# Opening of a hybrid short-convolution / RG-LRU block on eight cores: unscaled transposes, scaling in place, one chunked projection for two tiles, casts issued at once

## The chip, the cores and the metric

The kernel runs as one program on all 8 cores of one Trainium2 chip; cores 0 to 3 are one die, cores 4 to 7 the other. Each core works on two of the 16 sequences and never talks to another core. The metric is the device time in microseconds of the slowest core.

## The reference, cut to what matters

```python
c_act = jax.nn.silu(c)
mod = c_act @ w_ada + b_ada                        # (B, 3D)
shift, scale, gate = jnp.split(mod, 3, axis=-1)
h = _rmsnorm(x, g_norm) * (1.0 + scale[:, None, :]) + shift[:, None, :]
z = h @ w_in                                       # 1024 -> 8704 columns
sc_b, sc_c, sc_v, sc_g, rg_v, rg_g, m_a, m_b = jnp.split(z, split_idx, axis=-1)
u = _causal_dwconv(sc_c * sc_v, sc_conv_w, sc_conv_b)
y_a = (sc_b * u * jax.nn.silu(sc_g)) @ sc_w_out
v = _causal_dwconv(rg_v, rg_conv_w, rg_conv_b)
y_b = (_rg_lru(v, ...) * jax.nn.silu(rg_g)) @ rg_w_out
merged = sigmoid(m_a + b_merge[0]) * y_a + sigmoid(m_b + b_merge[1]) * y_b
x = _rmsnorm(x + gate[:, None, :] * (merged @ w_out), g_final)
```

x is (16, 2048, 1024) in float32. Scale and shift depend on the sequence and the channel, not on the frame.

## The kernel before, in words

A core's 4096 rows of x are eight tiles of 512 frames (tiles 0 to 3 are its first sequence). A tile is loaded as four blocks of 128 rows, squared and summed on ScalarE (L935), scaled to unit rms on VectorE into bf16 (L1132), and transposed so that channels lie on partitions (hT, 8 groups of 128 channels by 512 frames). TensorE then multiplies hT with pieces of w_in, 8 matmuls of 128x128 by 128x512 for each group of 128 output columns.

**Items.** `program()` lists the order of TensorE's work as items. `P` is a block of x; `ADA q` is a quarter of the adaLN product, which gives scale and shift for channel groups 2q and 2q+1 (32 matmuls with two columns, L780); `T i q` transposes groups 2q and 2q+1 of tile i; `A i j` and `B i j` are the four projections of conv piece j (zc, zv, then zg, zb), `R` those of the recurrence, `G` its block-diagonal gates (L846, L855), `Z` and `Y` the merge gates and output products, `O` the last product. `K 0 q` is a quarter of A and B of tile 0 and piece 0: the 2 of 8 matmuls of each group that need only channel groups 2q and 2q+1. In this table "piece A0" is the weights of conv piece 0, "piece A3" those of conv piece 3, and so on. Tiles 0 and 1 are worked side by side, so each weight piece is used by both (`OPEN`: A0 B0 for tile 0, a0 b0 for tile 1, then piece A1, ...). The other tiles follow one after the other.

**Scale and shift.** Before, for tiles 0 and 1 (L951 on ScalarE, L1152 on VectorE), the read of the transposed PSUM result applies scale and shift at once; it therefore waits for the sums of `ADA q` (`ada_prm`), and the two PSUM rows `pst` are used by one transpose item after the other.

**Weights.** Each piece is read from HBM as float32 (2 MB) and cast to bf16 by the DMA itself; these casts are issued by GpSimd (POOL queue, L1525) in program order between GpSimd's own work. There are eight places for pieces: ring0 to ring3 and ring4 (later also buffers), and the still unused prg_s, merged_s and rowsb_s. When a piece is used the first time it is also saved as bf16 to DRAM (`wsc<-...`, L1590, on SyncE's queue), and a place can be filled again only when TensorE is done with it and its save has landed. Later tiles reload from there. x of tile 0 goes to xb_s (blocks 0 to 2) and sgb_s (block 3); x of tile 1 goes to wout_s (four blocks, L1627), and its normalised form lies in merged_s.

**Order on the engines.** Each engine is in order. For ScalarE, VectorE, GpSimd and SyncE the order is a long string of letters (`ORDERS`), one letter per piece of work, which `in_turn` walks through. Before, the first cast waits until block 2 of x has landed:

```python
            if m == 0:
                w.wait_ge(*x_sem(("P", 0, 2)))
```

## Time and profile before

| | |
|---|---|
| three runs, slowest core | 1462.49, 1463.49, 1467.53 us (median 1463.49) |
| span of the profiled execution, slowest core (core 4) | 1452.3 us |
| median of the runs less that span | 11.2 us |
| spans of the eight cores | 1443.3 to 1452.3 us |
| TensorE busy (core 4) | 1391.3 us, 96% of the span |
| VectorE, ScalarE, GpSimd busy | 1007.6, 864.0, 386.2 us |
| DMA | 259.58 MB, mean 179 GB/s |

The profiled execution's own device time is not among the three runs; what lies around its span is taken as the 11.2 us by which the median of the three exceeds it. "Busy" is the time in which an engine executes; TensorE has 61 us in which it does not. An idle stretch is given with what ended it, for instance a DMA's landing. Times count from the start of the span of core 4 unless a core is named.

### The profile page before, as it was taken

How to read it: one execution, taken by the hardware profiler on the slowest of the kernel's cores; microseconds unless marked ns; L12 is line 12 of the kernel's file. 1: busy time of each engine (PE TensorE's matmuls, PEld its weight loads, DVE VectorE, ACT ScalarE, POOL GpSimd, SP SyncE). 2: the span in 40 equal slices, each digit the busy share in tenths (PEclk: the TensorE clock that was granted, in tenths of full speed). 3: DMA queues.
4: the chain of work that ended last, by engine and by line, in shares of the span. 5: the costliest groups of instructions: out<-in, count | busy, mean ns of one | idle time of the engine just before them, and what ended most of it. 6: DMA issues, size and time to landing. Idle time of an engine off the chain costs nothing.

```text
span 1452.3 us, 23616 instructions; the slowest of 8 cores (1443.3 to 1452.3 us)
## 1 busy us (share of the span) xinstructions
PE 1391.3 (96%) x6544; PEld 631.1 (43%) x6544; DVE 1007.6 (69%) x1477; ACT 864.0 (59%) x1290; POOL 386.2 (27%) x615
## 2 busy tenths in 40 slices
...
GB/s 204 169 197 237 216 196 199 201 224 202 204 137 217 174 158 214 167 229 206 122 151 195 207 189 147 140 212 206 152 149 176 204 207 150 149 118 176 211 63 73
DMA packets 70903, 259.58 MB, mean 179 GB/s; under 512 B 30068, under 2 KB 30196, under 8 KB 50680
## 3 DMA queue, kind: packets, MB, share of 16 engines
...
q14 instruction: 71, 0.58, 0.1%
HBM read 244.68 MB, written 39.33 MB: 196 GB/s over the span
## 4 chain that ended last, share of the span: by engine, by line
PE 87%; DMA 6%; DVE 3%; issue 2%; ACT 1%; POOL 1%; DVEq 0%; POOLq 0%; ACTq 0%; SPq 0%
PE bank L770 59%; PE bank L875 9%; PE bank L889 7%; PE bank L869 7%; DMA prg_s<-wall 2%; PE bank L855 2%; PE bank L846 2%; DMA wsc<-ring_s 1%; DMA ring_s<-wm 1%; PE bank L818 1%; DMA xb_s<-x 1%; DVE vbuf_s L1209 1%; DMA ring_s<-wsc 0%; DVE gx_s L1264 0%; DVE gx_s L1247 0%
## 5 line engine op out<-in xcount | busy, mean ns | idle before, releaser
L770 PE MATMUL bank<-hT_s,ring_s 128*128 128x512 bf16 x3984 | 880.3, 380 | 4.0 <-DMA ring_s<-wm 3.0
L770 PEld LDWEIGHTS bank<-hT_s,ring_s 128*128 128x128 bf16 x3984 | 389.5, 98 | 476.6 <-issue 8.4
L1209 DVE SCALAR_TENSOR_TENSOR vbuf_s<-rbuf_s,cst_s,vbuf_s 128x512 f32<-128x512 f32 x240 | 192.9, 804 | 81.2 <-ACT rbuf_s L983 63.8
L875 PE MATMUL bank<-prg_s,ring_s 128*128 128x512 bf16 x610 | 141.6, 379 | 0.0
L1447 POOL TENSOR_TENSOR merged_s<-ubuf_s,gbuf_s 128x512 bf16<-128x512 f32 x56 | 82.0, 1465 | 181.4 <-DVE gbuf_s L1293 166.7
L960 ACT ACTIVATE pbuf_s<-bank 128x512 f32<-128x512 f32 x64 | 37.9, 593 | 136.2 <-PE bank L770 135.0
L997 ACT ACTIVATE vbuf_s<-bank,cst_s 128x512 f32<-128x512 f32 x80 | 62.0, 775 | 84.7 <-PE bank L770 81.2
L1264 DVE TENSOR_TENSOR_SCAN gx_s<-gx_s,hst_s 128x512 f32<-128x512 f32 x80 | 102.8, 1293 | 0.2
L869 PE MATMUL bank<-pa_s,ring_s 128*128 128x512 bf16 x432 | 102.1, 379 | 0.0
L889 PE MATMUL bank<-wout_s,merged_s 128*128 128x512 bf16 x448 | 100.6, 379 | 0.0
L1073 ACT ACTIVATE ubuf_s<-bank,prm_s 128x512 f32<-128x512 f32 x64 | 44.0, 687 | 88.5 <-PE bank L770 88.4
L1285 DVE SCALAR_TENSOR_TENSOR ubuf_s<-ubuf_s,bank 128x512 f32<-128x512 f32 x64 | 43.7, 683 | 68.8 <-PE bank L869 68.2
L875 PEld LDWEIGHTS bank<-prg_s,ring_s 128*128 128x128 bf16 x610 | 59.6, 98 | 72.0
L1247 DVE SCALAR_TENSOR_TENSOR gx_s<-gx_s,vbuf_s 128x512 f32<-128x512 f32 x80 | 64.4, 811 | 26.5 <-ACT gx_s L1043 26.3
L1254 DVE TENSOR_TENSOR gx_s<-gx_s 128x512 f32<-128x512 f32 x80 | 67.5, 875 | 19.6 <-ACT gx_s L1066 19.2
L1025 ACT ACTIVATE vb_s<-vbuf_s 128x512 bf16<-128x512 f32 x80 | 50.2, 628 | 43.5 <-DVE vbuf_s L1209 42.0
L1293 DVE SCALAR_TENSOR_TENSOR gbuf_s<-gbuf_s,bank 128x512 f32<-128x512 f32 x64 | 43.8, 684 | 41.1 <-PE bank L875 40.9
L1169 DVE SCALAR_TENSOR_TENSOR ubuf_s<-pbuf_s,prm_s,ubuf_s 128x512 f32<-128x512 f32 x64 | 49.6, 775 | 31.9 <-ACT ubuf_s L967 20.4
L1434 POOL COPY hst_s<-gx_s 128x1 f32<-128x1 f32 x80 | 38.7, 485 | 123.3 <-DVE gx_s L1264 122.1
L1160 DVE TENSOR_TENSOR pbuf_s<-bank,pbuf_s 128x512 f32<-128x512 f32 x64 | 44.0, 687 | 37.9 <-PE bank L770 33.5
L1034 ACT ACTIVATE gx_s<-bank,prm_s 128x512 f32<-128x512 f32 x80 | 54.9, 686 | 21.8 <-PE bank L855 18.9
L889 PEld LDWEIGHTS bank<-wout_s,merged_s 128*128 128x128 bf16 x448 | 43.8, 98 | 52.9
...
## 6 DMA issues: line engine op xcount, KB each, us to landing
ring_s<-wsc SPq DMA_DIRECT2D x83, 1024.0 KB, 6.1
...
xb_s<-x SPq DMA_DIRECT2D x59, 512.0 KB, 5.7
out<-vbuf_s SPq DMA_DIRECT2D x22, 512.0 KB, 7.1
ring_s<-wall POOLq DMA_DIRECT2D x8, 1024.0 KB, 37.4
wsc<-ring_s SPq DMA_DIRECT2D x8, 1024.0 KB, 19.0
...
```

The lines of the kernel that those rows point to most:

```text
L770: ins = e.matmul(bk[:, :], lhsT=ws[:, o:o + 128], rhs=hT[i % 2][:, kc, :], start=(kc == 0), stop=(kc == 7))
L869: ins = e.matmul(bk[:, :], lhsT=ws[:, o:o + 128], rhs=pa_of(i)[:, kc, :], start=(kc == 0), stop=(kc == 7))
L875: ins = e.matmul(bk[:, :], lhsT=ws[:, o:o + 128], rhs=prg[:, i % 2, kc, :], start=(kc == 0), stop=(kc == NRC - 1))
L889: ins = e.matmul(bk[:, :], lhsT=merged_of(i)[:, kc, s * 128:(s + 1) * 128], rhs=wout[:, kc, hh * 512:(hh + 1) * 512], start=(kc == 0), sto ...
L997: e.activation(out=vbuf[:, n % 4, :], in_=bank_of("rv", n)[:, :], func=AF.Identity, scale=cst[:, C_RGW + 4 * j + 3:C_RGW + 4 * j + 4], bia ...
L1025: e.activation(out=vb[n % 4][:], in_=vbuf[:, n % 4, :], func=AF.Copy).then_inc(sems["vb_copy"], 1)
L1034: e.activation(out=trb[n % NG], in_=bank_of("gr", n)[:, :], func=AF.Tanh, scale=0.5, bias=par(Q_RBA + j)).then_inc(sems["tr_tanh"], 1)
L1209: e.scalar_tensor_tensor(out=v_, in0=rb_[:, t:t + TT], scalar=cst[:, C_RGW + 4 * j + t:C_RGW + 4 * j + t + 1], in1=v_, op0=ALU.mult, op1=A ...
L1247: e.scalar_tensor_tensor(out=tib[n % NG], in0=tib[n % NG], scalar=1.0, in1=vbuf[:, n % 4, :], op0=ALU.add, op1=ALU.mult).then_inc(sems["ti ...
L1254: e.tensor_tensor(out=tib[n % NG], in0=tib[n % NG], in1=trb[n % NG], op=ALU.mult).then_inc(sems["ti_root"], 1)
L1264: e.tensor_tensor_scan(out=trb[n % NG], data0=ab[n % NG], data1=tib[n % NG], initial=hst[:, j:j + 1], op0=ALU.mult, op1=ALU.add).then_inc( ...
L1447: e.tensor_tensor(out=merged_of(i)[:, j, :], in0=ubuf[u][:], in1=gbuf[u][:], op=ALU.add).then_inc(sems["merge"], 1)
```

## The change

1. x of tiles 0 and 1 is transposed unscaled, each item into a PSUM bank of its own (8 transposes, 128x1024 bf16), copied to hT by one instruction (ScalarE for even q, VectorE for odd q), and then scaled and shifted in place by VectorE, two 128x512 instructions for each tile and q (`hT_fit`, 16 in all), once `ADA q` is summed.
2. `K` exists for tile 1 as well (zc, zv, zg; its zb follows as a whole). The order of TensorE's items in the opening is new.
3. The four ADA items share one bank. `pst` is gone and its PSUM bank joins the rotation (NBK 7 to 8).
4. The first cast waits for nothing. x of tile 1 is issued after x of tile 0 and the constants, and only once the first w_ada piece has landed.
5. The four order strings are new over their whole length, and so are the places of a few pieces (piece R1 goes to merged_s and piece A3 to ring2, before the other way round).

```diff
 def program():
     p = [("P", t, s) for t in range(2) for s in range(4)]
-    p += [("ADA", 0, 0), ("T", 0, 0), ("ADA", 0, 1), ("T", 0, 1), ("T", 1, 0), ("T", 1, 1), ("ADA", 0, 2), ("T", 0, 2), ("T", 1, 2)]
-    p += [("K", 0, 0), ("K", 0, 1), ("K", 0, 2), ("T", 0, 3), ("T", 1, 3), ("ADA", 0, 3), ("K", 0, 3)]
+    p += [("T", 0, 0), ("T", 0, 1), ("T", 0, 2), ("T", 0, 3), ("ADA", 0, 0), ("ADA", 0, 1), ("T", 1, 0), ("T", 1, 1), 
+          ("T", 1, 2), ("T", 1, 3), ("ADA", 0, 2), ("K", 0, 0), ("K", 0, 1), ("K", 1, 0), ("ADA", 0, 3), ("K", 1, 1), 
+          ("K", 0, 2), ("K", 1, 2), ("K", 0, 3), ("K", 1, 3)]
...
         def chunk(it):
-            q = it[2]
+            _, i, q = it
             ws = weights(it)
-            have_hT(0, q)
-            for c, kind in enumerate(("zc", "zv", "zg", "zb")):
-                bk = fresh(kind, 0) if q == 0 else bank_of(kind, 0)
+            have_hT(i, q)
+            for c, kind in enumerate(("zc", "zv", "zg", "zb")[:4 - i]):
+                bk = fresh(kind, i) if q == 0 else bank_of(kind, i)
...
+        def hT_fit(it):
+            _, i, q = it
             w.wait_ge("ada_prm", q + 1)
-            w.wait_ge("tr", tev[it][0])
-            src = bank_of("tr1", n_of[it])[:, 0:TT // 2].bitcast(BF16)
-            e.tensor_scalar(out=hT[i % 2][:, kc, :], in0=src, scalar1=par(Q_G + 8 * b + kc), scalar2=par(Q_SH + 8 * b + kc), op0=ALU.mult,
-                            op1=ALU.add).then_inc(sems["hT_dve"], 1)
+            w.wait_ge("hT_act", tev[("T", i, q)][1])
+            w.wait_ge("hT_dve", tev[("T", i, q)][2])
+            for kc in (2 * q, 2 * q + 1):
+                ins = e.tensor_scalar(out=hT[i][:, kc, :], in0=hT[i][:, kc, :], scalar1=par(Q_G + kc), scalar2=par(Q_SH + kc), op0=ALU.mult, op1=ALU.add)
+            ins.then_inc(sems["hT_fit"], 1)
...
-            if m == 0:
-                w.wait_ge(*x_sem(("P", 0, 2)))
...
-        def load_x1():
-
-            for s in range(4):
-                e.dma_start(out=x1f[:, s * D:s * D + D], in_=x_d[TT + s * 128:TT + s * 128 + 128, :]).then_inc(sems[f"d_x1_{s}"], 16)
+        def load_x1(it):
+            s = it[2]
+            w.wait_ge(*pl.landed[("ada", 0, 0)])
+            e.dma_start(out=x1f[:, s * D:s * D + D], in_=x_d[TT + s * 128:TT + s * 128 + 128, :]).then_inc(sems[f"d_x1_{s}"], 16)
```

TensorE at the start of the program, before. L780 is `ADA`, L805 is `T` (sgb_s holds tile 0, merged_s tile 1), L818 is `K`:

```order
L780 MATMUL bank0<-slb_s,ring0_s 128x2 x32
L805 MATMUL pst<-ident_s,sgb_s 128x128 x4
L805 MATMUL bank1<-ident_s,sgb_s 128x128 x4
L780 MATMUL bank2<-slb_s,ring1_s 128x2 x32
...
L780 MATMUL bank6<-slb_s,ring2_s 128x2 x32
L805 MATMUL pst<-ident_s,sgb_s 128x128 x4
L805 MATMUL bank0<-ident_s,sgb_s 128x128 x4
L805 MATMUL pst<-ident_s,merged_s 128x128 x4
L805 MATMUL bank1<-ident_s,merged_s 128x128 x4
L818 MATMUL bank2<-hT0_s,prg_s 128x512 x2
```

The same place now, down to the first product of tile 1 (L795 is `ADA`, L809 is `T`, L820 is `K`):

```order
L809 MATMUL bank3<-ident_s,sgb_s 128x128 x8
L795 MATMUL bank4<-slb_s,ring0_s 128x2 x32
L795 MATMUL bank4<-slb_s,ring1_s 128x2 x32
L809 MATMUL bank5<-ident_s,merged_s 128x128 x8
L809 MATMUL bank6<-ident_s,merged_s 128x128 x8
L809 MATMUL bank7<-ident_s,merged_s 128x128 x8
L809 MATMUL bank0<-ident_s,merged_s 128x128 x8
L795 MATMUL bank4<-slb_s,ring2_s 128x2 x32
L820 MATMUL bank1<-hT0_s,prg_s 128x512 x2
L820 MATMUL bank2<-hT0_s,prg_s 128x512 x2
```

All transposes of tile 0 moved ahead of the first `ADA`, and all four transpose items of tile 1 (before: three, and the fourth behind `K 0 2`) now stand between the second `ADA` and the first `K`.

SyncE's queue at the start, before, and under it now (`xb`, `sgb_s`: tile 0; `wout_s`: tile 1):

```order
L1572 DMA xb2_s<-x 128x1024
L1630 DMA cst_s<-cst 128x168
L1631 DMA ctt_s<-ct 128x16
L1627 DMA wout_s<-x 128x1024 x4
L1572 DMA sgb_s<-x 128x1024
```

```order
L1578 DMA xb2_s<-x 128x1024
L1578 DMA sgb_s<-x 128x1024
L1636 DMA cst_s<-cst 128x168
L1637 DMA ctt_s<-ct 128x16
L1633 DMA wout_s<-x 128x1024 x4
```

Block 3 of tile 0 moved from the last place to the fourth. GpSimd's queue at the start, before and now (L1397 and L1405 are the reciprocal roots for the rms):

```order
L1397 TENSOR_TENSOR stat_s<-stat_s,mhalf_s 128x1 x2
L1525 DMA ring0_s<-wada 128x2x2048
L1525 DMA ring1_s<-wada 128x2x2048
L1525 DMA ring2_s<-wada 128x2x2048
L1525 DMA prg_s<-wall 128x2x2048
L1397 TENSOR_TENSOR stat_s<-stat_s,mhalf_s 128x1
```

```order
L1531 DMA ring0_s<-wada 128x2x2048
L1543 MEMSET vbuf_s 128x128
...
L1531 DMA ring1_s<-wada 128x2x2048
L1531 DMA ring2_s<-wada 128x2x2048
L1531 DMA prg_s<-wall 128x2x2048
L1531 DMA ring3_s<-wada 128x2x2048
L1531 DMA rowsb_s<-wall 128x2x2048
```

Six casts now stand ahead of the first reciprocal root, which before came ahead of all of them.

## Rows read from the trace of the kernel before

**Rows 1.** Cores: time from first to last instruction, and granted clock.

```profile
core 0: 1451.4 us, clock 0.994
core 4: 1452.3 us, clock 0.992
```

**Rows 2.** Stages of core 4: busy us, instructions, clock, DMA share, GB/s.

```profile
60.00:100.00 40.00, 40.00 (x183) 17.90 (x182) 23.23 (x35) 11.97 (x19) 12.78 (x24) 0.98 1.02 201
100.00:150.00 50.00, 44.45 (x197) 19.50 (x196) 38.01 (x51) 29.58 (x45) 19.39 (x33) 0.93 1.01 220
...
55.00:60.00 5.00, 2.75 (x22) 1.25 (x19) 1.78 (x7) 2.60 (x4) 1.43 (x2) 0.80 1.00 161
```

**Rows 3.** TensorE in order of time: start, us, [idle before, what ended it].

```profile
30.70 0.58 PE L805 MATMUL pst<-ident_s,sgb_s 128*128 128x128 bf16 x4 [2.86 <-DVE sgb_s L1132]
...
45.60 8.09 PE L818 MATMUL bank<-hT_s,prg_s 128*128 128x512 bf16 x24 [2.44 <-DMA prg_s<-wall]
...
53.97 0.61 PE L805 MATMUL bank<-ident_s,merged_s 128*128 128x128 bf16 x8
54.41 0.94 PE L780 MATMUL bank<-slb_s,ring_s 128*128 128x2 bf16 x32
57.60 3.20 PE L818 MATMUL bank<-hT_s,prg_s 128*128 128x512 bf16 x8 [2.25 <-ACT hT_s L951]
...
67.96 13.98 PE L770 MATMUL bank<-hT_s,rowsb_s 128*128 128x512 bf16 x64
...
110.27 3.62 PE L770 MATMUL bank<-hT_s,merged_s 128*128 128x512 bf16 x16
...
142.31 1.01 PE L855 MATMUL bank<-cmb_s,wg_s 128*128 128x512 bf16 x2 [5.55 <-DVE cmb_s L1235]
```

**Rows 4.** The same on core 0, at its wait of the same place.

```profile
138.48 0.59 PE L855 MATMUL bank<-cmb_s,wg_s 128*128 128x512 bf16 x2 [1.75 <-DVE cmb_s L1235]
```

**Rows 5.** DMA issues: start on the issuing engine, us to issue.

```profile
3.91 2.69 SPq L1627 DMA_DIRECT2D wout_s<-x  x4
6.64 0.44 SPq L1572 DMA_DIRECT2D sgb_s<-x  x1
...
10.89 2.41 POOL L1525 DMA_DIRECT2D ring_s<-wada  x3
13.30 0.72 POOL L1525 DMA_DIRECT2D prg_s<-wall  x1
...
55.13 0.71 POOL L1525 DMA_DIRECT2D merged_s<-wall  x1 [13.57 <-PE bank L805]
```

**Rows 6.** DMA issues in narrow windows: KB, us from issue to landing.

```profile
wout_s<-x SPq DMA_DIRECT2D x1, 512.0 KB, 14.8
sgb_s<-x SPq DMA_DIRECT2D x1, 512.0 KB, 19.9
prg_s<-wall POOLq DMA_DIRECT2D x1, 1024.0 KB, 32.0
merged_s<-wall POOLq DMA_DIRECT2D x1, 1024.0 KB, 50.2
```

**Rows 7.** DMA queues, packets, MB, share; 2:5, 10.9:14, 16:20 (two), 28:40 us.

```profile
q1 hardware_dynamic: 179, 0.67, 83.5%
...
q1 hardware_dynamic: 275, 1.01, 107.4%
...
q0 software_dynamic: 105, 0.43, 69.4%
q1 hardware_dynamic: 118, 0.42, 38.8%
...
q0 software_dynamic: 515, 1.98, 100.8%
```

**Rows 8.** GpSimd and VectorE in order of time, around a save's landing.

```profile
119.46 0.77 POOL L1525 DMA_DIRECT2D ring_s<-wall  x1 [5.81 <-DMA wsc<-ring_s]
...
121.29 0.75 DVE L1169 SCALAR_TENSOR_TENSOR ubuf_s<-pbuf_s,prm_s,ubuf_s 128x512 f32<-128x512 f32 x1 [2.63 <-POOL ubuf_s L1491]
```

More of the change, by code:

```diff
@@ L25 @@
 LATE_SAVES = 3
+WG_AT = ("R", 0, 1)
 V_POOL = ()
@@ L29 @@
 PRG_POOL = (2,)
-NBK = 7
+NBK = 8
 NXB = 3
@@ L292, in group @@
             nonlocal nb, t
+            if 0 < seen.get("ada", 0) and self.adas < 4 and nb % NBK == self.bank[("ada", 0)]:
+                nb += 1
             k = nb % NBK
@@ L445, in put @@
             w[engine].setdefault(letter, []).append(arg)
-        for engine, letters in (("ACT", "234"), ("DVE", "245"), ("POOL", "1"), ("SP", "c1")):
+        for engine, letters in (("ACT", "234"), ("DVE", "245"), ("POOL", "1"), ("SP", "c")):
             for letter in letters:
@@ L451, in list_words @@
             if k == "P":
-                put("SP", "x", it) if i != 1 else None
+                put("SP", "x" if i != 1 else "1", it)
                 put("ACT", "x", it)
@@ L458, in list_words @@
                 put("DVE", "d", j)
+            elif k == "K":
+                put("DVE", "f", it)
             elif k == "T":
@@ L461, in list_words @@
                     put("SP", "t", i)
-                put("ACT", "h", it, 0)
-                put(*(("DVE", "h", it) if i < 2 and it != ("T", 1, 3) else ("ACT", "h", it, 1)))
+                if i < 2:
+                    put(*(("DVE", "h", it) if j % 2 else ("ACT", "h", it, 0)))
+                else:
+                    put("ACT", "h", it, 0)
+                    put("ACT", "h", it, 1)
             elif k == "A":
@@ L758, in have_hT @@
         def have_hT(i, q=3):
-            _, a, d = tev[("T", i, q)]
-            w.wait_ge("hT_act", a)
-            w.wait_ge("hT_dve", d)
+            if i < 2:
+                w.wait_ge("hT_fit", n_of[("K", i, q)] + 1)
+            else:
+                w.wait_ge("hT_act", tev[("T", i, q)][1])
         def z_group(it, kind, m, off, stride):
@@ L822, in conv_in @@
         def conv_in(it):
-            if it != ("A", 0, 0):
+            if it[1:] not in ((0, 0), (1, 0)):
                 z_group(it, "zc", n_of[it], 0, 512)
@@ L827, in conv_gate @@
         def conv_gate(it):
+            if it[1:] not in ((0, 0), (1, 0)):
+                z_group(it, "zg", n_of[it], 256, 512)
             if it != ("B", 0, 0):
-                z_group(it, "zg", n_of[it], 256, 512)
                 z_group(it, "zb", n_of[it], 384, 512)
```

157 lines of the change are left out of this document (75 added, 82 removed).

## The prediction, made before the changed kernel ran

> **What bounds the kernel now.** I read the stages first: from 60 to 100 us TensorE has no idle at all, from 100 to 150 it is busy 44.45 of 50 [rows 2]. So the kernel is TensorE's own work, plus the time before it runs without a break, plus one hole of 5.55 us at 142 us [rows 3]. An edit of the opening is worth what it moves in TensorE's schedule, provided the next resource keeps up. That resource is the DMA: its share is 1.00 to 1.02 in the stages from 55 to 150 us [rows 2]. Then the timeline of TensorE. Its first 512-wide product starts at 45.60 and waits for piece A0, which was issued at 13.30 and needed 32.0 us [rows 3, 5, 6]. Piece A0 is used up at 67.96, where piece A1 begins [rows 3]. Between lie 22.4 us for 64 products that take 13.98 us when undisturbed, as the 64 of piece A1 do [rows 3]. The other 8.4 us are: 2.9 because the first 24 took 8.09 instead of 5.2 (their clock had not risen after an idle stretch), 2.25 of waiting for scale and shift of the last quarter, 1.5 because the next 8 took 3.20 instead of 1.7 (granted clock 0.80 there), and 1.8 for transposes and the last ADA [rows 2, 3].
>
> **The parts of the change and their price.**
>
> *Casts at once.* A cast's first packet comes late: with the first issued at 10.89, the software queue has none from 10.9 to 14 [rows 5, 7]. Issued at about 1 us, casts so begin near 5 us instead of near 15. The bytes up to piece A0 stay the same: 4.19 MB of x and four pieces. x alone runs at 1.01 MB in 3.1 us, a piece (1.05 MB) at the cast rate of 1.98 MB in 12 us takes 6.4 us [rows 7]; together 12.9 + 25.4 us, from 2 us on, gives 40.3 for piece A0 as the lower bound, and 45.3 as before is the upper one [rows 5, 6]. I take 43. Six issues of 0.7 to 0.8 us each [rows 5] now stand ahead of GpSimd's first reciprocal root, but they are over by about 7 us, before it had work.
>
> *x now shares turns with the casts.* From 16 to 20 us both queues are busy, and each moves about as many packets (118 and 105), x 0.42 MB in 4 us [rows 7]. So a block of x (0.52 MB) costs 1.6 us alone and 5.0 us beside casts. Before, only the last blocks met the casts: the fourth block of tile 1 was issued at about 6 us and needed 14.8, so it landed near 20.7, block 3 of tile 0 at 6.64 + 19.9 = 26.5, 5.9 us later [rows 5, 6]. Now everything after 5 us meets them. By then 0.67 MB has moved [rows 7]; 3.52 MB are left, at 0.105 MB per us 33.5 us, so x of tile 1 is complete at 38.5, and I add 1 us because the last block before took 5.9 us and not 5.0: 39.5. The ends: 15.8 if x kept its rate alone, 44.6 if all 6.7 blocks take 5.9 us. I stay near the shared rows. x of tile 0 is complete near 20, well before anyone needs its product.
>
> *New order on TensorE.* The four transpose items of tile 1 stand ahead of the third ADA and of the first K, and TensorE is in order. From the last block's landing (26.5) to the transposes that waited for it (30.70) it took 4.2 us [rows 3, 6]; I take 4.0, for VectorE came from the sums of an ADA then. Four items are 32 transposes: 2.4 us at 8 in 0.61, 4.6 us at 4 in 0.58 [rows 3]; I take 3.0. The ADA takes 0.94 [rows 3]. The first K then starts at 39.5 + 4.0 + 3.0 + 0.9 = **47.4**, 1.8 us later than before, and piece A0 (43) no longer decides.
>
> *What stands behind it is shorter.* The 64 products take 13.98 us, the last ADA 0.94. Its piece was there without a wait at 54.41 before [rows 3]; now it is issued 10 us earlier and wanted after 22 products, at 52 or 53: no wait. K 1 1, K 0 2 and K 1 2 (20 products, 4.4 us) stand behind it and cover the sums and the scaling of the last quarter, which before left 2.25 us idle and a lower clock. If that cover failed, the price would be those 2.25 + 1.5 us again. The clock of the first products is the open term: 0 or the 2.9 us as before; transposes and an ADA run just ahead now and before there was an idle stretch of 2.44 us [rows 3], so I take half, 1.4. Piece A0 is used up at 47.4 + 14.0 + 0.9 + 1.4 = **63.7** instead of 67.96: **4.3 us gained**.
>
> The Trainium skill (TensorE: Matmul & The Clock Gate, What's actually happening) says that the throttled state is the default and that activity releases it. The trace agrees as far as it goes: after idle 24 products took 8.09 us, later 64 took 13.98 [rows 3]. By that rule the transposes and the ADA would have released the clock and the open term would be 0, which makes the sum 1.4 us shorter; by the row of the first K it would be 2.9.
>
> *VectorE and ScalarE.* Seven scaling reads on VectorE and nine on ScalarE become eight copies and 16 in-place instructions. A 512-wide VectorE instruction takes at most 0.75 us [rows 8], so the 16 are at most 12 us, spread over 25 to 55 us; from 55 to 60 VectorE was busy 1.78 of 5 [rows 2]. They hide behind the landings of the ADA pieces. The extra bank removes no wait, since TensorE waits for no bank in these rows.
>
> *Does the gain survive?* The tightest piece is A3: issued at 55.1, 50.2 us to landing, so 105.3; its first product is at 110.27 [rows 3, 5, 6]. 5.0 us of slack take a shift of 4.3. Saves are issued earlier by the same 4.3 us and take a third of the DMA, some 1.4 us of delay for the casts, and the earlier start gives up to 2 back. So no new wait of more than 1 us.
>
> *The hole at 142 us.* It comes from GpSimd's queue: a cast waits 5.81 us for a save of the place's old piece, the tap product behind it is late, VectorE idles 2.63 us for it [rows 8], and then its backlog keeps TensorE's gate products waiting. Saves land earlier by 4.3 us or more now, as does all else, so the hole shrinks only where the save was late by itself. Core 0 has 1.75 us there instead of 5.55 and still ends only 0.9 us earlier [rows 1, 4], so on the slowest core no more than that 0.9 can be gained. I take 0.9.
>
> **Sum.** 4.3 + 0.9 = 5.2 us. Against the profiled execution: span 1452.3 to 1447.1, plus the 11.2 us by which the median of the runs exceeds that span: **1458.3 us**. The new order strings elsewhere hold the same work; TensorE has next to no idle there to win, and I give them 0, with 2 us either way.
>
> **The rivals.** A difference under 0.3%, 4.4 us, can hardly be told from no change here.
>
> *A, x of tile 1 does not gate.* If its turns are better and it lands by 35, the first K starts with piece A0 at 43, and A0 is used up at 59.3, 8.7 us gained. Slack of 5.0 us at piece A3 plus the 2 us of the earlier start caps this at about 7, plus 0.9: 1455.6. For it: the two queues move more than one alone, and the casts' early start is real. Against it: 118 to 105 packets.
>
> *B, the gain is eaten.* x of tile 1 lands at 42 to 44, or piece A3 comes as much later as the earlier saves push it. Each us beyond 39.5 costs one. 1 to 3 us remain: 1461.5. For it: the upper cadence of 5.9 us gives 44.6. Against: the DMA as a whole cannot be slower than before.
>
> *C, slower.* The same gate, priced to its end: break-even is a landing at 39.5 + 4.3 = 43.8, and slower by more than 0.3% begins at 48.2. With 50 us, the first K starts at 57.9, A0 is used up at 74.2, and the time is 1463.5 + 6.2 = 1469.7. For it: x of tile 1 is issued only when the first w_ada piece has landed, stands behind x of tile 0 and the constants, and meets casts all the way; before, this tile was complete at about 20.7. Against: it needs x to get clearly less than every second turn.
>
> *D, the change doesn't do what it says:* the first K still waits 2 us or more for the last ADA because the shared bank or VectorE's order holds it; then 2.25 + 1.5 us come back and 1462 remains. It is counted with B.
>
> **How the numbers follow.** Forecast 0.40, A 0.17, B with D 0.28, C 0.15. The forecast's own range, with 37.5 to 41.5 for x and 0 to 2.9 for the clock, is 1455 to 1461.5. The range for 8 in 10 takes in A's bound with 2 us of new order and the mild half of C: 1452 to 1466. Faster by over 0.3% means under 1459.1: A, three quarters of the forecast and a little of B, 0.49. Slower means over 1467.9: most of C, and a new wait made by the order strings, 0.13. Within: 0.38.
>
> **What would show it.** In the profile after: the first software packets near 5 us; the last block of tile 1 landing near 39.5; TensorE idle before the transposes of merged_s, ended by VectorE's normalisation of merged_s; the first L820 row near 47.4 without a wait for prg_s; no idle before the K items behind the last ADA; the first product from rowsb_s near 63.7; no wait over 1 us for piece A3. The prediction is wrong if x of tile 1 lands before 35 or after 44, if a wait for a cast appears between 90 and 130 us, or if the hole at 142 us grows or the order strings open one elsewhere.

## The result

| | before | after |
|---|---|---|
| median, slowest core | 1465.11 us (7 runs) | 1477.17 us (7 runs) |
| lowest | 1461.1 us | 1469.11 us |
| ratio after / before | | **1.0073, 95% interval 1.0048 to 1.0097** |
| span of the slowest core, profiled | 1452.3 us (core 4) | 1469.5 us (core 3) |
| TensorE busy on it | 1391.3 us | 1393.6 us |

The medians include disturbed executions, the ratio does not. The change makes the kernel slower by 0.7%, some 10.7 us; 1458.3 had been predicted, 5.2 us faster. TensorE's busy time has grown by 2.3 us only between these two cores (by 6.8 us on core 3 itself, 1386.8 us before), so most of the rest is waiting.

**The profile after.** The cores, to be set beside [rows 1] (span, granted clock). They lie 15 us apart now, 9 before: the longest have the lowest clock, and as will be seen both go with waits that only some cores have.

```profile
core 1: 1454.3 us, clock 0.991
core 3: 1469.5 us, clock 0.982
core 4: 1463.8 us, clock 0.985
```

The stages of core 3, columns as in [rows 2]. From 60 to 100 us TensorE has no idle in either kernel, and from 100 to 150 us it is even busier, 47.78 us. The loss is not there.

```profile
60.00:100.00 40.00, 40.00 (x187) 18.10 (x186) 25.83 (x40) 12.46 (x20) 14.97 (x27) 1.00 1.02 200
100.00:150.00 50.00, 47.78 (x223) 21.53 (x221) 41.09 (x56) 33.65 (x52) 20.79 (x34) 1.00 1.00 229
```

TensorE's opening on core 3 (start, us, [idle before, what ended it]), which answers to [rows 3]. L809 is a transpose, L795 an ADA, L820 the K items, L785 ordinary projections.

```profile
30.37 0.94 PE L795 MATMUL bank<-slb_s,ring_s 128*128 128x2 bf16 x32 [1.20 <-DVE ss_s L1139]
48.89 3.54 PE L809 MATMUL bank<-ident_s,merged_s 128*128 128x128 bf16 x32 [17.59 <-DVE merged_s L1134]
...
53.07 4.91 PE L820 MATMUL bank<-hT_s,prg_s 128*128 128x512 bf16 x22
...
58.62 7.50 PE L820 MATMUL bank<-hT_s,prg_s 128*128 128x512 bf16 x34
...
67.68 2.54 PE L785 MATMUL bank<-hT_s,rowsb_s 128*128 128x512 bf16 x11
```

TensorE stands still for 17.59 us until tile 1 is normalised, the first K starts at 53.07, and piece A0 is used up at 67.68. Before, that was 67.17 on this same core and 67.96 on core 4 [rows 3]: the opening has gained nothing. Core by core the step to piece A1 moved by -0.5 to +1.6 us.

The same view of core 3 far behind the opening, where from 470 to 600 us core 3 of the kernel before waits once, 0.36 us for hT_s at 494 us:

```profile
502.99 3.61 PE L785 MATMUL bank<-hT_s,ring_s 128*128 128x512 bf16 x16 [1.11 <-DVE gbuf_s L1187]
...
511.20 3.61 PE L785 MATMUL bank<-hT_s,ring_s 128*128 128x512 bf16 x16 [0.28 <-ACT gx_s L1036]
...
532.31 2.32 PE L878 MATMUL bank<-prg_s,ring_s 128*128 128x512 bf16 x10 [1.96 <-POOL prg_s L1477]
...
550.92 0.59 PE L849 MATMUL bank<-vb_s,wg_s 128*128 128x512 bf16 x2 [1.18 <-DVE ring_s L1317]
...
572.78 6.14 PE L785 MATMUL bank<-hT_s,ring_s 128*128 128x512 bf16 x16 [5.72 <-DMA ring_s<-wsc]
```

Here is the loss. The first three waits stand on all eight cores alike, with one more of 0.4 to 1.2 us for sgb_s at 494 to 499 us on seven of them. The last one, for the reload of a weight piece, is 1.9, 5.7, 4.1 and 5.5 us on cores 0, 3, 4 and 7 and absent on the others; it costs more than itself, as the 16 matmuls behind it take 6.14 us in place of 3.61 (granted clock 0.50 from 572 to 576 us, the lower of the two levels, 1.2 GHz). Behind 600 us TensorE waits nowhere.

The products of prg (L878, L875 before) serve as milestones, core by core:

```profile
408.45 2.32 PE L878 MATMUL bank<-prg_s,ring_s 128*128 128x512 bf16 x10
```

From this one to that of 532.31 TensorE takes 123.9 us on each of the eight cores, and 119.4 us on each of the eight before: 4.5 us. From there to the fourth one behind it, it takes 65.0 us on core 3, 59.0, 62.7 and 64.2 on cores 0, 4 and 7, and 55.2 to 55.4 on the other four; before, 55.2 to 57.1. From there to the last one it takes 844 us in both. So the slowest cores, core 3 after and core 4 before, compare like this: 3.2 us ahead of 408.45 (before, 405.22), 4.5 us up to 532.31, 8.9 us behind it (65.0 against 56.1) and 0.6 us at the end make the 17.2 us between the spans. The first 3.2 us are not explained. At that milestone the cores lie anywhere from 397 to 405 us before, 403 to 409 after and 398 to 405 in e1 below, and part of the difference is the wait for a late weight piece at 304 to 311 us, which both kernels have (1.3 to 5.5 us before, 0.2 to 5.5 after).

### The profile page after: what moved, and what is told of

It is laid out like the page before. It is cut to its first block, busy times and chain, and to the rows that moved or that the text cites. A ratio compares the mean times of both kernels' runs of the same rounds, so it can differ in the third digit from the quotient of the medians.

```text
span 1469.5 us, 23623 instructions; the slowest of 8 cores (1454.3 to 1469.5 us)
## 1 busy us (share of the span) xinstructions
PE 1393.6 (95%) x6544; PEld 632.6 (43%) x6544; DVE 1015.5 (69%) x1490; ACT 857.9 (58%) x1285; POOL 372.4 (25%) x615
## 3 DMA queue, kind: packets, MB, share of 16 engines
q0 software_dynamic: 8416, 32.25, 14.6%
## 4 chain that ended last, share of the span: by engine, by line
PE 78%; DVE 7%; DMA 7%; issue 4%; POOL 1%; ACT 1%; DVEq 0%; SPq 0%; POOLq 0%; ACTq 0%
PE bank L785 52%; PE bank L878 9%; PE bank L872 7%; PE bank L892 6%; DVE vbuf_s L1217 2%; PE bank L858 2%; PE bank L849 2%; DMA wout_s<-x 2%; DMA wsc<-ring_s 1%; DMA ring_s<-wm 1%; DMA ring_s<-wada 1%; DVE gx_s L1272 1%; DMA out<-ring_s 1%; PE bank L820 1%; DVE ubuf_s L1177 1%
## 5 line engine op out<-in xcount | busy, mean ns | idle before, releaser
L785 PE MATMUL bank<-hT_s,ring_s 128*128 128x512 bf16 x4048 | 902.0, 382 | 13.6 <-DMA ring_s<-wsc 6.6
L785 PEld LDWEIGHTS bank<-hT_s,ring_s 128*128 128x128 bf16 x4048 | 397.6, 98 | 499.3 <-issue 36.0
L1217 DVE SCALAR_TENSOR_TENSOR vbuf_s<-rbuf_s,cst_s,vbuf_s 128x512 f32<-128x512 f32 x240 | 189.2, 788 | 81.0 <-ACT vbuf_s L999 36.0
L878 PE MATMUL bank<-prg_s,ring_s 128*128 128x512 bf16 x610 | 142.0, 380 | 2.0 <-POOL prg_s L1477 2.0
L878 PEld LDWEIGHTS bank<-prg_s,ring_s 128*128 128x128 bf16 x610 | 59.7, 98 | 74.5 <-issue 4.0
L1177 DVE SCALAR_TENSOR_TENSOR ubuf_s<-pbuf_s,prm_s,ubuf_s 128x512 f32<-128x512 f32 x64 | 51.2, 800 | 49.5 <-ACT ubuf_s L969 27.6
L1255 DVE SCALAR_TENSOR_TENSOR gx_s<-gx_s,vbuf_s 128x512 f32<-128x512 f32 x80 | 60.3, 755 | 35.3 <-ACT gx_s L1045 35.2
L985 ACT ACTIVATE rbuf_s<-bank 128x512 f32<-128x512 f32 x80 | 47.4, 592 | 49.6 <-PE bank L785 49.4
L1301 DVE SCALAR_TENSOR_TENSOR gbuf_s<-gbuf_s,bank 128x512 f32<-128x512 f32 x64 | 43.8, 684 | 40.6 <-PE bank L878 39.4
L1168 DVE TENSOR_TENSOR pbuf_s<-bank,pbuf_s 128x512 f32<-128x512 f32 x64 | 43.9, 686 | 37.3 <-PE bank L785 33.5
L892 PEld LDWEIGHTS bank<-wout_s,merged_s 128*128 128x128 bf16 x448 | 43.9, 98 | 52.8
```

The lines of the kernel that those rows point to most:

```text
L785: ins = e.matmul(bk[:, :], lhsT=ws[:, o:o + 128], rhs=hT[i % 2][:, kc, :], start=(kc == 0), stop=(kc == 7))
L878: ins = e.matmul(bk[:, :], lhsT=ws[:, o:o + 128], rhs=prg[:, i % 2, kc, :], start=(kc == 0), stop=(kc == NRC - 1))
L892: ins = e.matmul(bk[:, :], lhsT=merged_of(i)[:, kc, s * 128:(s + 1) * 128], rhs=wout[:, kc, hh * 512:(hh + 1) * 512], start=(kc == 0), sto ...
L1177: e.scalar_tensor_tensor(out=ub[:], in0=pb[:, 1:1 + TT], scalar=par(Q_SCW + 3 * j + 1), in1=ub[:], op0=ALU.mult, op1=ALU.add).then_inc(sem ...
L1217: e.scalar_tensor_tensor(out=v_, in0=rb_[:, t:t + TT], scalar=cst[:, C_RGW + 4 * j + t:C_RGW + 4 * j + t + 1], in1=v_, op0=ALU.mult, op1=A ...
L1255: e.scalar_tensor_tensor(out=tib[n % NG], in0=tib[n % NG], scalar=1.0, in1=vbuf[:, n % 4, :], op0=ALU.add, op1=ALU.mult).then_inc(sems["ti ...
```

## Where x of tile 1 lost its time

DMA issues in narrow windows, us from issue to landing: the last block of tile 1 and the constants, after (core 3); then the constants before (core 4).

```profile
wout_s<-x SPq DMA_DIRECT2D x1, 512.0 KB, 24.8
cst_s<-cst SPq DMA_DIRECT2D x1, 84.0 KB, 19.3
ctt_s<-ct SPq DMA_DIRECT2D x1, 8.0 KB, 21.9
```

```profile
cst_s<-cst SPq DMA_DIRECT2D x1, 84.0 KB, 7.6
```

x of tile 0 was complete at 18.9 us, as predicted (20). Then the queue carried 92 KB of constants until 25.8, and the four blocks of tile 1 landed at 30.6, 35.1, 41.3 and 45.7, one in 5.0 us. The constants are few bytes and many packets. The queues of core 3 from 18 to 30 us:

```profile
DMA packets 818, 2.27 MB, mean 189 GB/s; under 512 B 194, under 2 KB 279, under 8 KB 818
...
q0 software_dynamic: 411, 1.61, 80.4%
q1 hardware_dynamic: 407, 0.67, 21.1%
```

411 packets of casts against 407 of the other queue: turn for turn, however small the packet. 279 packets are under 2 KB; the casts' are 3.9 KB on average, so these 279 are put down to the other queue, and each cost a turn in which a cast moves about 4 KB. Before, the constants ran without casts beside them, 7.6 us from issue to landing. So a shared queue has to be priced in packets. The prediction did so for x and left the constants out of its sum.

## The experiments

All ratios are to the kernel before, in the same session on the same chip. Two places were in question: the opening, and the strings of `ORDERS` behind it. First the two were parted.

**e1.** The changed kernel; the strings behind the opening are those of before.

```diff
 "DVE": "10xnxnxn4xn25hhdfxnxndfxnxnhffhdffdffpgpugbub"
-       "pgubpugbvsvsccpugbpugbivscvscpiugb..."
+       "pgubpgubvsvsccpgubpgubivscvspciugb..."
```

> The changed kernel, but behind the opening (from the third and fourth conv piece's work on) the four order strings are those of before. Theory (the loss comes from the new order strings behind the opening, the opening itself is worth nothing): TensorE's waits near 500, 530 and 570 us go, the wait at 310 us is 3 us again, time 1463 to 1467 beside about 1465 of before. Rival (the new opening, the eight-bank rotation or the other places of pieces R1 and A3 cause the loss): 1473 or more, with those waits still there.

Measured: **1.0011** (0.9995 to 1.0027). The new opening by itself is worth nothing that can be told. At 490 to 600 us core 3 has this:

```profile
498.51 7.07 PE L785 MATMUL bank<-hT_s,ring_s 128*128 128x512 bf16 x32 [0.63 <-ACT hT_s L953]
...
555.36 3.61 PE L785 MATMUL bank<-hT_s,ring_s 128*128 128x512 bf16 x16 [1.00 <-DMA ring_s<-wsc]
```

The four waits are gone and the reload costs 1.0 us. x of tile 1 still landed at 44.9 to 47.5 on the eight cores.

**e2.** The reverse: the opening of before, the new strings behind it.

```diff
 "DVE": "01xnxn4x2n5dxnxxhnxnxndnhhhdhhdhpgupbgub"
-       "pgubpgubvsvsccpgubpgubivscvspciugb..."
+       "pgubpugbvsvsccpugbpugbivscvscpiugb..."
```

> The kernel before, but behind the opening the four order strings are those of the changed kernel; opening, banks (seven) and places are those of before. Theory: the waits near 500, 530 and 570 us appear here too, time 1472 to 1477. Rival: about 1465, since strings alone do nothing.

Measured: **1.0086** (1.0068 to 1.0104), the whole loss. With the strings came new waits of 1.2 and 1.2 us at 493 and 505 us, reload waits of 4.0, 3.9, 3.2 and 1.8 us on cores 4, 7, 1 and 2, and, on all eight cores, a wait of 2.9 to 3.2 us for ubuf_s at 219 to 226 us, which before does not have.

**e3 and e4, the opening with three of its edits taken back.** The casts wait for block 2 of x again, x of tile 1 is asked for at once, and GpSimd makes its constants first; the transposes, the scaling in place and the chunks of piece A0 stay. e3 has the new strings, e4 the old ones.

```diff
+            if m == 0:
+                w.wait_ge(*x_sem(("P", 0, 2)))
...
-            w.wait_ge(*pl.landed[("ada", 0, 0)])
...
-"POOL": "w1wwwwwhrrxxxxw..."
+"POOL": "1hrrwwwwwwxxxxw..."
```

> The changed kernel, but the first cast waits again for block 2 of x, and x of tile 1 waits for nothing; GpSimd's constants and halo copies stand ahead of the casts. Theory (x of tile 1 gates the first conv products because it shares turns with the casts): x of tile 1 lands near 21 us instead of 45.7, the first K starts with piece A0 near 46 instead of 53, the first product from rowsb_s comes near 61 instead of 67.7, and the time falls by 6 to 7 us against the changed kernel, to about 1469. Rival (piece A0 or the scaling is the gate, x is hidden): first K not before 50, time unchanged near 1475.

> Both edits together: cast gate as before and order strings of before behind the opening. Theory: gains add, 1457 to 1460, faster than before by 5 to 7 us. Rival (the DMA takes the gain back at the pieces wanted from 100 to 130 us): new waits for casts there, 1463 to 1466.

Measured: e3 **1.0039** (1.0024 to 1.0054), e4 **0.9977** (0.9963 to 0.9990). e4 is faster than both kernels, and e4 against e1 is 0.34% by the opening alone. TensorE of core 3 in e4:

```profile
45.56 7.57 PE L820 MATMUL bank<-hT_s,prg_s 128*128 128x512 bf16 x22 [3.49 <-DMA prg_s<-wall]
...
62.83 12.47 PE L785 MATMUL bank<-hT_s,rowsb_s 128*128 128x512 bf16 x57
```

x of tile 1 is there at 24 to 26 us, and piece A0 alone decides, at 43.9 to 46.0. It is used up at 60.6 to 63.2, which is 3 to 7 us ahead of before, core by core (5.5 on average): the gain that had been predicted, and by another way. The measured time falls by 3.4 us of it. The pieces behind it are now waited for, 3.22 us on core 3 at 108.68 us, and the spans are 3.1 to 13.7 us shorter on seven cores and 3.9 longer on core 3.

**e5.** e1, with x of tile 1 asked for at once and the casts too.

```diff
-            w.wait_ge(*pl.landed[("ada", 0, 0)])
```

> e1 (changed opening, order strings of before behind it), but x of tile 1 waits for no w_ada piece; the casts are still issued at once. In the changed kernel the last block of tile 1 landed at 45.7 us and not at 39.5. Theory (the SyncE wait for the first w_ada piece, which lands at 19 us, adds the missing us, the shared turns do the rest): last block near 41 to 42, first K near 49 to 50, first product from rowsb_s 3 to 4 us earlier than in e1, ratio to before 0.997 to 0.999. Rival (turns alone set it, the wait is hidden): last block at 45 or later, ratio as e1, 1.001.

Measured: **0.9994** (0.9979 to 1.0009). The issues come at 3.92 to 5.97 us in place of 19.10 to 20.87, and the last block lands no sooner, 46.6 on core 3. Us from issue to landing:

```profile
wout_s<-x SPq DMA_DIRECT2D x1, 512.0 KB, 40.6
```

So SyncE's wait was not what held x back; with the casts issued at once, the turns were.

**e16.** e1 with the casts' gate back and nothing else.

```diff
+            if m == 0:
+                w.wait_ge(*x_sem(("P", 0, 2)))
```

> The new opening with old orders, and one thing back: the casts wait for block 2 of x of tile 0. x of tile 1 still waits for the first w_ada piece, GpSimd still asks for w pieces ahead of its constants. If the casts' gate is what gains (x blocks land before the casts take turns), x of tile 1 lands before 40 us and the ratio is 0.997 to 0.999, as with all three parts back (0.9977). If x of tile 1 has to be asked for at once as well, it lands at 40 or later and the ratio is 1.000 to 1.002.

Measured: **1.0003** (0.9989 to 1.0016). x of tile 1 now waits for a w_ada piece that itself starts late, and its last block lands at 44.4 to 50.8 us. Neither of the two edits does it by itself: x of tile 1 asked for early (e5) gives nothing, nor do the casts behind x of tile 0 (e16), and with both, e4, there is a gain. The third edit in e4, GpSimd's constants ahead of its casts, was not tried apart.

**Which part of the strings.** e6 has the new strings for tiles 0 and 1 alone, e7 for tile 2 alone, both on e1. e8 has VectorE's and GpSimd's new strings over the whole length and the others' old ones.

```diff
 "DVE" of e7, tile 2:
-  "vsttcvsttOcx...zsvpgcOuibxNsvpncgubivsmmpzzguibvspccgubivsmmpzczguib...zsztttvcvOsyNYc"
+  "vstctvstctOx...vspczguxObinNvspcugbivsmmpzcugbizvscpugbivsmmpczugbz...zzttcctOvsyNY"
```

> e1, but with the new order strings from behind the opening up to the start of tile 2's recurrence; from there those of before. Theory (the loss sits in tile 2, between 480 and 575 us): TensorE gains the small waits near 220 us (1 to 2 us) and none near 500 to 575; ratio to before 1.001 to 1.003. Rival (the loss grows from the first tiles' order, by loads that get late): waits at 570 us as in the changed kernel, ratio 1.006 or more.

> e1, but with the new order strings for tile 2 alone, from the start of its recurrence to that of tile 3. Theory: the waits of 1.2, 1.1, 0.3 and 2.0 us near 490 to 530 and a late reload near 570 come back, ratio to before 1.004 to 1.008. Rival: no such waits, ratio 1.001.

> e1, but VectorE's and GpSimd's strings are the new ones over the whole length, ScalarE's and SyncE's behind the opening those of before. Theory (TensorE's waits near 500 and 530 us end with VectorE's and GpSimd's instructions, so these two strings make them): ratio to before 1.005 to 1.009. Rival (ScalarE's or SyncE's string is late and the others only pass it on): ratio 1.001 to 1.003.

Measured: e6 **1.0007** (0.9992 to 1.0021), e7 **1.0048** (1.0030 to 1.0066), e8 **1.0069** (1.0047 to 1.0091). e6 has new waits of 1.5 to 2.4 us at 220 us on all eight cores, yet its time is not longer by what can be told. e7 has all of the waits of after at 494 to 532 us, and e8 has those for sgb_s, gbuf_s and prg_s, and one more of 1.6 us for hT_s: the new strings of VectorE and GpSimd suffice to make them.

What VectorE does around the first of them can be read from the traces. Core 3 after:

```profile
476.70 0.75 DVE L1177 SCALAR_TENSOR_TENSOR ubuf_s<-pbuf_s,prm_s,ubuf_s 128x512 f32<-128x512 f32 x1 [1.05 <-POOL ubuf_s L1499]
...
488.33 1.81 DVE L1177 SCALAR_TENSOR_TENSOR ubuf_s<-pbuf_s,prm_s,ubuf_s 128x512 f32<-128x512 f32 x1 [0.68 <-POOL ubuf_s L1499]
...
492.11 1.27 DVE L1272 TENSOR_TENSOR_SCAN gx_s<-gx_s,hst_s 128x512 f32<-128x512 f32 x1
493.30 1.69 DVE L1255 SCALAR_TENSOR_TENSOR gx_s<-gx_s,vbuf_s 128x512 f32<-128x512 f32 x1
494.92 3.47 DVE L1217 SCALAR_TENSOR_TENSOR vbuf_s<-rbuf_s,cst_s,vbuf_s 128x512 f32<-128x512 f32 x3
498.31 0.68 DVE L1248 SCALAR_TENSOR_TENSOR sgb_s<-sgb_s,bank 128x512 f32<-128x512 f32 x1
```

and the same piece of the kernel before:

```profile
473.24 1.27 DVE L1264 TENSOR_TENSOR_SCAN gx_s<-gx_s,hst_s 128x512 f32<-128x512 f32 x1
...
475.13 1.67 DVE L1169 SCALAR_TENSOR_TENSOR ubuf_s<-pbuf_s,prm_s,ubuf_s 128x512 f32<-128x512 f32 x1
...
479.88 3.26 DVE L1209 SCALAR_TENSOR_TENSOR vbuf_s<-rbuf_s,cst_s,vbuf_s 128x512 f32<-128x512 f32 x3
483.06 0.68 DVE L1240 SCALAR_TENSOR_TENSOR sgb_s<-sgb_s,bank 128x512 f32<-128x512 f32 x1
```

TensorE's gate product of this piece is at 483.84 before and at 496.28 after. The read that gives a bank back (sgb_s) starts 0.8 us ahead of it before and 2.0 us behind it after. Both strings have the same operations ahead of this piece's taps (L1217, L1209 before), in another order (`zczguib` before, `czugbzi` after; z is a scan, u the two operations on ubuf_s, of which L1177, L1169 before, is the first). Before, two scans stand ahead of u, and the trace shows no idle of VectorE from 449 to 480 us. After, one of them stands behind u, and from 473 to 489 us VectorE idles 2.5 us, of which 1.05 and 0.68 are for the ubuf_s that GpSimd makes. That is nearly the 2.8 us by which the read is late. So what seems to be lost is cover: in the old order other work fills the time until GpSimd's result is there. This is a reading of two traces; which of the moves does it was not tested.

**e9, e10, e11: VectorE's order put back in parts of tile 2.** e9: at 480 to 510 us; e10: at 512 to 530 us; e11: VectorE, GpSimd and ScalarE over both. e12 is e11 with the opening of e3.

```diff
 "DVE" of e9:
-  "vspczguxObinNvspcugbivsmmpzcugbizvscpugbivsmmpczugb"
+  "zsvpgcOuibxNsvpncgubivsmmpzzguibvspccgubivsmmpzczguib"
 "DVE" of e10:
-  "gbiimzsvsvtmmzzttcctOvsyNY"
+  "bmgziistvmmzsztttvcvOsyNYc"
```

> The changed kernel with VectorE's old order put back in one stretch of tile 2 alone, 53 steps of its string around 480 to 510 us (the scan and the multiplies of one piece again behind the gate of the next, where the new order has them ahead of its taps). Theory (VectorE gives the banks back late there): the waits of 1.2 us for sgb and 1.1 us for gbuf at 497 and 503 us go from every core, the one of 2.0 us for prg at 532 stays, and the ratio to the kernel before falls from 1.007 to about 1.0055. Rival (the waits come from GpSimd or ScalarE, whose order stays): the waits stay and the ratio stays at 1.007.

> The changed kernel with VectorE's old order put back in the other stretch of tile 2 alone, 26 steps around 512 to 530 us (the last scans ahead of the taps of the next recurrence and ahead of the additions of the output). Theory: the last scan is late in the new order, so GpSimd's product prg is late and TensorE waits 2.0 us for it at 532 us; with the old order that wait goes, the additions and the store behind them come earlier by some us, and with them the reload for which TensorE of the slowest cores waits up to 5.7 us at 570. Ratio about 1.003 to 1.005. Rival (the late reload has a cause of its own): only the 2.0 us go, ratio about 1.006.

> The changed kernel with the old orders of VectorE, GpSimd and ScalarE put back in tile 2 from its second third on (480 to 535 us), everything else as changed. Theory (this stretch holds the loss): the ratio falls from 1.007 to that of the kernel with new orders in tiles 0 and 1 alone, 1.0007, at most 1.002. Rival (small delays all along the new orders add up): not below 1.004.

> As the one before, with the opening in which the casts wait for block 2 of x again, x of tile 1 is asked for at once and GpSimd makes its constants first. If the two effects add, as they did with the old orders everywhere (0.9977), the ratio is 0.997 to 0.999. If the new orders of tiles 0 and 1 give back what the opening gains (the waits for casts at 104 and 128 us), it is 1.000 to 1.002.

Measured: e9 **1.0109** (1.0096 to 1.0123), e10 **1.0084** (1.0071 to 1.0096), e11 **1.0078** (1.0064 to 1.0092), e12 **1.0039** (1.0026 to 1.0052). Every one missed its number: none recovers anything. The waits they aimed at do go (e9 and e11 have none at 494 to 503 us), but new ones come ahead of them, and as a late TensorE gives VectorE time to catch up, their going proves little. Core 3 of e11, SyncE's issues and then TensorE:

```profile
447.55 0.33 SPq L1578 DMA_DIRECT2D xb_s<-x  x1
447.97 0.38 SPq L1588 DMA_DIRECT2D ring_s<-wsc  x1
```

```profile
457.08 3.15 PE L785 MATMUL bank<-hT_s,ring_s 128*128 128x512 bf16 x7 [5.70 <-DMA ring_s<-wsc]
```

In SyncE's new string a load of x stands ahead of this reload, where before the reload came first. The buffer of x is set free by engines that now ran in the old order, the reload stood behind the wait for it, and TensorE waited 3.4 to 6.5 us for it on the eight cores (0 to 0.9 in after). In e9, with VectorE's order alone put back, it was 5.4 to 8.3 us at the same place. In e10 GpSimd was left in the new order, and its late product prg costs 4.2 us at 528 in place of 2.0. So the strings of four engines are one schedule: a part put back on one of them does not tell what that part costs.

**e13, e14, e15.** e13: the old strings of all four engines for tile 2, up to about 525 us. e14: old strings up to there and new ones behind. e15: e10 with GpSimd's old order there as well.

```diff
 e13, "ACT", the end of the stretch put back, and what stays new behind it:
-  "ftvrsefvrsq" + "wwaborvsow..."
+  "tfesfvrqsvr" + "wwaborvsow..."
```

> The changed kernel with the old orders of all four engines, SyncE's with them, for the whole of tile 2 (320 to 535 us), new before and behind. Theory (tile 2's new orders hold the loss, and the run before missed since SyncE's order, an x load ahead of a reload, no longer fitted the other engines): the waits at 455, 497, 503 and 532 us are all gone and the ratio is 1.000 to 1.002. Rival (the orders of tiles 0 and 1 and those behind tile 2 each add some): 1.003 or more.

> The new opening, old orders through tile 2, new orders of all engines from tile 3 to the end. Theory: TensorE waits nowhere in that part under either order, so the ratio is that of the new opening with old orders, 1.001 (0.9995 to 1.0027). Rival (the new orders cost some there too): 1.003 or more.

> The changed kernel with the old orders of VectorE and of GpSimd put back for the end of tile 2 alone (512 to 530 us). With VectorE's alone TensorE waited 4.2 us for prg at 530 in place of 2.0, with GpSimd still in the new order behind it. If the two orders belong together, the wait at 530 is under 0.5 us on every core and the ratio falls to 1.004 to 1.006. If the wait comes from VectorE's lateness carried in from the waits at 497 and 503, it stays near 2 us and the ratio near 1.007.

Measured: e13 **1.0076** (1.0055 to 1.0097), e14 **1.0060** (1.0037 to 1.0084), e15 **1.0112** (1.0091 to 1.0133). Against the theory again, and the traces show why: the cut itself lay in the critical place. ScalarE's two strings differ right behind it ("abwvrosw" and "wwaborvs"), and on every core of e13 and e14 TensorE has a wait that neither kernel has. Core 0 of e14:

```profile
528.30 5.30 PE L785 MATMUL bank<-hT_s,ring_s 128*128 128x512 bf16 x16 [1.97 <-ACT ubuf_s L1075]
...
566.40 5.13 PE L785 MATMUL bank<-hT_s,ring_s 128*128 128x512 bf16 x16 [4.98 <-DMA ring_s<-wsc]
```

(e15: 5.5 us for the same ubuf_s.) These runs tell something else of use: here too 2 us of delay at 528 us, from another cause than in after, are followed by a wait of 3 to 6 us for a reload on some cores. In e14 that holds for cores 0, 2, 4 and 7; its core 1, with the 1.96 and no late reload, ends at 1453.6, core 0 at 1462.1.

**How a delay of 2 us can cost 8.** This is read from the traces; no run isolates it. SyncE's issues on core 3 after, and below them their us from issue to landing (the reload of 537.75, the store of 540.84, the reload of 565.36):

```profile
534.65 3.01 SPq L1578 DMA_DIRECT2D xb_s<-x  x2
537.75 0.38 SPq L1588 DMA_DIRECT2D ring_s<-wsc  x1
540.84 4.69 SPq L1628 DMA_DIRECT2D out<-ring_s  x2
...
560.55 0.34 SPq L1628 DMA_DIRECT2D out<-ring_s  x1
565.36 3.53 SPq L1588 DMA_DIRECT2D ring_s<-wsc  x5
```

```profile
ring_s<-wsc SPq DMA_DIRECT2D x1, 1024.0 KB, 9.2
out<-ring_s SPq DMA_DIRECT2D x1, 512.0 KB, 8.5
ring_s<-wsc SPq DMA_DIRECT2D x1, 1088.0 KB, 7.2
```

Two loads of x, a reload and a store are asked for within 6.2 us. Before, the same reload was issued at 518.87, 5.6 us ahead of the store at 524.46 and not 3.1; the reload took 5.9 us and the store 3.0:

```profile
out<-ring_s SPq DMA_DIRECT2D x1, 512.0 KB, 3.0
```

The output is built in a place of the ring, so the next output waits for the store. VectorE on core 3 after:

```profile
549.49 1.29 DVE L1317 TENSOR_TENSOR ring_s<-bank,rowsb_s 128x512 f32<-128x512 f32 x2 [4.38 <-DMA out<-ring_s]
```

Its 4.38 us push the last store from 23.7 us behind the product of prg (before, 540.13 - 516.47) to 28.2 (560.55 - 532.31). The reload into that same place can be issued only when the store has landed, 565.36, and needs 7.2 us: 572.6, and TensorE starts at 572.78. On core 1 after, the issues are spaced alike (3.1 us from reload to store), but the reload took 6.1 us and the store 4.1; the last store stands at 23.9 and no wait follows. So the close spacing alone does not do it; why the transfers took longer on some cores stays open. The reload had nearly no margin to begin with: TensorE waited 0.6 to 1.7 us for it on four cores of the kernel before, and up to 2.6 us in e6, which has no wait at 528 us.

**e17 and e18, cut where the strings read alike.** e17: the changed kernel with the old strings of all four engines from the start of tile 2 through this reload (320 to 580 us). e18: e1 with the new strings there alone.

```diff
 e17, "SP":
-  "trrrxxoorrxoxxorrrrrxxxrxrorrrrtrrrrrxxroorxorrrrrr"
+  "trrrxxoorrxxxororrrrxxxrroxrrrrtrrrrrxrxoorxorrrrrr"
```

> The changed kernel with the old orders of all four engines from the start of tile 2 through the reload at 570 us, cut where old and new read alike on each engine; new orders before and behind. Theory (that stretch holds the loss: 4.3 us of waits at 497 to 532 us on every core, which make the reload at 550 to 573 us 2 to 6 us late on some): TensorE waits nowhere at 480 to 550 us but 0.6 us for hT_s, the reload waits are at most 2 us, the ratio is 1.000 to 1.002. Rival (new orders cost some wherever they stand): 1.004 or more.

> The new opening, old orders, and the new orders of all four engines from the start of tile 2 through the reload at 570 us alone. Theory: nearly the whole loss, ratio 1.005 to 1.008, with the waits of 1.2, 1.1, 0.3 and 2.0 us at 497 to 532 on every core and a reload 2 to 6 us late on the slowest. Rival: 1.001 to 1.003.

Measured: e17 **1.0018** (1.0009 to 1.0027), e18 **1.0062** (1.0049 to 1.0075); both ratios as expected. Core 3 of e17 and core 4 of e18, its slowest:

```profile
501.37 7.07 PE L785 MATMUL bank<-hT_s,ring_s 128*128 128x512 bf16 x32 [0.61 <-ACT hT_s L953]
...
558.59 3.61 PE L785 MATMUL bank<-hT_s,ring_s 128*128 128x512 bf16 x16 [1.37 <-DMA ring_s<-wsc]
```

```profile
503.13 3.61 PE L785 MATMUL bank<-hT_s,ring_s 128*128 128x512 bf16 x16 [1.11 <-DVE gbuf_s L1187]
...
532.44 2.32 PE L878 MATMUL bank<-prg_s,ring_s 128*128 128x512 bf16 x10 [1.95 <-POOL prg_s L1477]
...
571.05 5.41 PE L785 MATMUL bank<-hT_s,ring_s 128*128 128x512 bf16 x15 [5.21 <-DMA ring_s<-wsc]
```

One stretch of 260 us holds most of the loss: 0.62% by itself, and 0.18% is left without it. The milestones agree: up to the product of prg e17 takes the 119.5 us of the old order on every core, e18 the 123.9 of after. In e17 the reload waits on the eight cores are 0, 2.7, 0, 1.4, 3.2, 0, 3.0 and 0 us: where they exceed 2 us, against the expectation of at most 2, the cores end at 1459.6 to 1461.0. These three are also the latest at the first product of prg already (232.6 to 236.1 us, the others 227.1 to 231.9), and the waits of 1.5 to 2.4 us at 220 us, in the new order of tile 1, are in e17 too and not in e1. What makes the 0.18% that is left was not parted further.

## Why the prediction was wrong

**Wrong step, the one that decides: "The new order strings elsewhere hold the same work; TensorE has next to no idle there to win, and I give them 0, with 2 us either way."** They cost 0.86% on the old opening (e2), some 12.5 us, and 0.62% in one stretch alone (e18), against at most 2 us (0.14%) in the prediction. That TensorE had no idle to win is true and reads in one direction only: a full engine can lose. The price was bounded by what the trace of before showed idle and not by how thin the margins were: a bank read 0.8 us ahead of the gate product (483.06 and 483.84), and reload waits of 1.0 and 1.7 us on cores 0 and 7 of before. The prediction gave "slower" 0.13, and named the strings only with that chance's last part.

**Wrong step: x of tile 1 complete at 39.5.** It was 45.7 on core 3 and 45.0 to 46.6 over the cores. The block's price beside casts, 5.0 us, was right to the tenth ((45.7 - 25.8) / 4). What was missing is the constants, 6.9 us between the last block of tile 0 (18.9) and the start of tile 1's blocks (25.8): the sum counts the 4.19 MB of x and has no term for them, though rival C names them; they were some hundreds of turns. 39.5 + 6.9 = 46.4. The upper end of the step, 44.6, did not hold it either. The casts' start near 5 us was too early as well: on core 3 the first was issued at 1.55, and the software queue's first packets came between 7 and 8 us (before, on core 4, issued at 10.89, between 15.5 and 16). That helped x and did not make up for the constants. e5 speaks against the other cause, the wait of SyncE: without it the last block landed at 46.6.

**The first K at 47.4** became 53.07. From landing to the first K it took 7.4 us, against 7.9 in the sum (4.0 + 3.0 + 0.9): right. That piece A0 no longer decides was right, and 43 for it too low: 45.25, as before. The casts started early and the DMA's total to that point did not shrink.

**The 64 products behind it** took 14.6 us with the last ADA (53.07 to 67.68), against 16.3 in the sum. Both terms were too dear. The cover of the last quarter worked, there is no idle before 58.62, so rival D is out. And the open term of the clock was near 0, not 1.4: 22 products in 4.91 us after transposes and an ADA (4.9 to 5.4 on the cores, 4.8 at the rate of piece A1) at a granted clock of 1.00 from 53 to 58 us, and in e4 7.57 us after 3.49 us of idle, at 0.50 from 46 to 50 us. The prediction put the slow first 24 products of before down to the clock too; there the profile has a granted clock of 1.00 from 46 to 52 us, so for that run the products' own time is all that shows it. The prediction had weighed here the Trainium skill (TensorE: Matmul & The Clock Gate, What's actually happening), by which activity releases the clock; the 0 that the prediction drew from it is what the trace of after shows. Piece A0 used up: 63.7 predicted, 67.68 measured, a gain of 4.3 us turned into none.

**The rivals.** C is the nearest, by its mechanism: x of tile 1 is the gate and comes late by casts' turns. But 45.7 lay between its break-even of 43.8 and the 48.2 of "slower", and with the shorter K stretch break-even was in truth a landing at 45 to 46: C's place gave no loss. B was the nearest in kind, a gain that is eaten, but it kept 1 to 3 us of it, and without the strings nothing was kept: 1.0011 (0.9995 to 1.0027) in e1.

**Piece A3, within 1 us:** right, no wait at 110 us after. In e3 and e4, where the gain was real, waits for casts of 0.3 to 3.2 us did appear at 99 to 131 us, so the 5.0 us of slack at piece A3 did not cover the pieces around it. **The hole at 142 us, 0.9 gained:** it is 2.21 us on core 3 and 1.4 to 3.1 on the others, 1.4 to 5.55 before; less on the slowest core, and nothing of it in the time.

**Sum by measured terms:** opening 0.1% (e1, not to be told from 0), strings 0.6 to 0.9% (e18, e2), against 0.7% measured.
